# Slice loads ahead of unit loads, the own scans at the end, and a rearranged output stage in an eight-core hybrid layer

**Profile.** The page is one execution under the profiler, slowest core; times in us unless marked ns, Lnnn a source line. Parts: engine busy times, 40 slices in busy tenths (PEclk is TensorE's granted clock), DMA queues, the critical chain, the costliest instruction groups (busy, mean ns, idle before and its releaser), DMA issues.

```text
span 686.7 us, 9812 instructions; the slowest of 8 cores (672.7 to 686.7 us)
## 1 busy us (share of the span) xinstructions
PE 547.0 (80%) x3810; PEld 483.8 (70%) x3810; DVE 475.4 (69%) x863; ACT 355.4 (52%) x564; POOL 156.9 (23%) x73
## 2 busy tenths in 40 slices
PE   2667999759899639485595998744899999999993
PEld 1217999747788428284573886633899999999992
DVE  2499299486747972949678598797456666666664
ACT  3526663644559481835628368344555555555533
POOL 0060361530001000000000000050645555555510
PEclk9966999979999958897887999985899999999998
DMA  8997585860007151505314359030456655655501
GB/s 254 343 331 245 173 208 150 196 214 1 1 1 246 31 172 43 214 5 210 153 63 165 118 190 352 4 123 1 130 178 185 184 184 183 185 185 185 184 1 61
DMA packets 24974, 103.93 MB, mean 151 GB/s; under 512 B 2528, under 2 KB 6624, under 8 KB 21856
## 3 DMA queue, kind: packets, MB, share of 16 engines
q1 hardware_dynamic: 22912, 95.97, 42.8%
q10 hardware_dynamic: 2016, 7.34, 3.9%
HBM read 99.09 MB, written 1.05 MB: 146 GB/s over the span
## 4 chain that ended last, share of the span: by engine, by line
PE 55%; DVE 24%; DMA 10%; ACT 8%; issue 2%; SPq 0%; POOL 0%; DVEq 0%; ACTq 0%
PE psum L1126 18%; PE psum L1139 9%; PE psum L1004 9%; DMA wmod_rest<-in_w_mod 7%; PE psum L896 4%; PE psum L1035 3%; PE psum L1015 3%; DMA x_own<-in_x_own 3%; PE psum L982 2%; PE psum L961 2%; DVE x_own L1190 2%; DVE gated_input L1451 1%; DVE xc L1327 1%; PE psum L924 1%; DVE x L1639 1%
## 5 line engine op out<-in xcount | busy, mean ns | idle before, releaser
L546 POOL TENSOR_TENSOR stream_lo<-stream_raw,stream_hi 128x1024 fp32r<-128x1024 f32 x44 | 106.3, 2439 | 335.6 <-ACT stream_hi L795 335.6
L1126 PE MATMUL psum<-h_hi,stream_hi 128*128 128x258 f32 x352 | 101.8, 289 | 8.0 <-DVE h_lo L1678 7.9
L1126 PE MATMUL psum<-h_lo,stream_hi 128*128 128x258 f32 x352 | 100.8, 286 | 0.0
L1126 PE MATMUL psum<-h_hi,stream_lo 128*128 128x258 f32 x352 | 100.7, 286 | 0.0
L1695 DVE TENSOR_TENSOR act<-silu_gate,conv_val 128x256 f32<-128x256 f32 x22 | 43.5, 1975 | 53.9 <-ACT silu_gate L838 53.8
L1126 PEld LDWEIGHTS psum<-h_hi,stream_hi 128*128 128x128 f32 x352 | 67.8, 193 | 9.6 <-issue 8.6
L795 ACT ACTIVATE stream_hi<-stream_raw 128x1024 fp32r<-128x1024 f32 x66 | 67.1, 1051 | 11.8 <-PE psum L1139 11.3
L1126 PEld LDWEIGHTS psum<-h_lo,stream_hi 128*128 128x128 f32 x352 | 68.3, 194 | 0.0
L1126 PEld LDWEIGHTS psum<-h_hi,stream_lo 128*128 128x128 f32 x352 | 67.8, 193 | 0.0
L1004 PE MATMUL psum<-x_unit_hi,wxr_hi 128*128 128x256 f32 x224 | 65.8, 294 | 0.0
L1004 PE MATMUL psum<-x_unit_lo,wxr_hi 128*128 128x256 f32 x224 | 64.5, 288 | 0.0
(11 more groups left out here) (297 smaller groups left out, 1429.1 us busy)
## 6 DMA issues: line engine op xcount, KB each, us to landing
stream_raw<-in_stream SPq DMA_DIRECT2D x66, 512.0 KB, 4.2
wmod_rest<-in_w_mod SPq DMA_DIRECT2D x8, 2048.0 KB, 8.9
win_raw<-in_w_in SPq DMA_DIRECT2D x14, 512.0 KB, 6.9
x_tokens<-in_x_tokens ACTq DMA_DIRECT2D x14, 512.0 KB, 6.2
x_unit<-in_x_units SPq DMA_DIRECT2D x7, 1024.0 KB, 10.6
wmod<-in_w_mod SPq DMA_DIRECT2D x3, 2048.0 KB, 28.1
gate_w<-in_gates SPq DMA_DIRECT2D x11, 512.0 KB, 4.9
x_own<-in_x_own SPq DMA_DIRECT2D x4, 1046.0 KB, 12.7
```

Source lines behind the costliest of these rows:

```text
L546: nc.gpsimd.tensor_tensor(s_lo[c][:], s_raw[raw_at(n)][:], s_hi[c][:].bitcast(F32), ALU.subtract).then_inc(s_slo["pool"], 1)
L1126: mm = pe.matmul(psum[:, bank, 0:EXT], w_part[c][:, kt, :], x_part[:, kt, :], start=(kt == 0 and w_part is s_hi and x_part is h2_hi), stop ...
```

**Starting point.**

| | us |
|---|---|
| median of 3 runs | 693.86 |
| the runs | 688.43, 693.86, 697.42 |
| the profiled execution | 688.55 |
| span of its slowest core (core 0) | 686.7 |
| spans of the other cores | 672.7 to 685.5 |
| busy in the span: PE, DVE, ACT, POOL | 547.0, 475.4, 355.4, 156.9 |
| mean granted TensorE clock | 0.903 |

**Computes.**

```python
sh1, sc1, g1, sh2, sc2, g2 = adaln(c, w_mod[l], b_mod[l])        # silu(c) @ w_mod, six slices of 1024
h = modulate(rms_norm(x, norm1_g[l]), sh1, sc1)
out_l, _ = token_mixer(h, hc, ...)
x = x + g1 * out_l
x = x + g2 * conv_ffn(modulate(rms_norm(x, norm2_g[l]), sh2, sc2), w_up[l], ffn_conv_w[l], ffn_conv_b[l], w_down[l])
return rms_norm(x, final_g)

# recurrence, for both directions d, first over the context, then over the latent tokens
r = sigmoid(xr @ w_a + b_a);  i = sigmoid(xr @ w_i + b_i)
log_a = -LRU_C * r * softplus(-lam);  a = exp(log_a)
u = sqrt(-expm1(2.0 * log_a)) * (i * xr)
h_t = a_t * h_(t-1) + u_t
rnn_l = gelu(xg) * (h_forward + h_backward)
out_l = concat([rms_norm(rnn_l, gn_rnn), rms_norm(a_l, gn_attn)]) @ w_out
```

**Change tried.**

1. **SP**: in each step the load of slice j+1 is issued first, ahead of `x_unit` j+2 and the gate weights.
2. **Decay rates**: `SCALED` and its two column tiles go. VectorE multiplies the rates of passes 4 to 8 too (20 more instructions of 128x256), and ScalarE's tanh and exp wait for them, one instruction for each pass instead of four.
3. **Own scans**: `own_part` goes. Behind the last state VectorE makes, for each of the four tiles, the forward scan, the backward scan, their sum and the product with gelu, and releases the tile.
4. **Output stage**: the reciprocal roots come from ScalarE's square root and a reciprocal on VectorE. The sum of the recurrent squares stands one group of products earlier on TensorE. The low parts of stream tiles 8, 9 and 10 are made by VectorE in this stage; tile 11 is GpSimd's, and waits until h2 is done; the slots are turned by four (`cut_at`). The last two squares of x1 are summed on TensorE. The shift of h2 moves to ScalarE, with two semaphores (`s_h2sh`, `s_edge`) between the scale, the shift, the masking of the two edge columns, and the cut.

The diff, cut to its core:

```diff
-SCALED = range(4, 9)
-RATED = [sum(q not in SCALED for q in range(p + 1)) for p in range(N_PASS)]
...
-LO_BY = [None if k == "out" else "pool" if k in "gv" else "dve" for k, n in STREAM]
+FIRST_POOL = OUTS + 3
+LO_BY = [None if k == "out" else "pool" if k in "gv" and i >= FIRST_POOL else "dve" for i, (k, n) in enumerate(STREAM)]
...
-    return (n - OUTS) % CUT_RING
+    return (n - OUTS + EARLY) % CUT_RING
...
                 for j in range(UNITS):
+                    load_mod2(j + 1)
                     if j + 2 < UNITS:
                         load_unit(j + 2)
                     for p in STEP_PASSES[j]:
                         if p + GATE_RING < N_PASS:
                             load_gates(p + GATE_RING)
-                    load_mod2(j + 1)
...
# GpSimd, stream_lo
-                    if n < OUTS + EARLY:
-                        pool.wait_ge(s_used, n - EARLY + 1)
+                    if n == FIRST_POOL:
+                        pool.wait_ge(s_h2lo, KD)
...
# ScalarE
                 def rate_tanh(p):
-                    if p in SCALED:
...
-                    act.wait_ge(s_s, RT * RATED[p])
+                    act.wait_ge(s_s, RT * (p + 1))
                     act.activation(t[:, :, 0:n], r[:, :, 0:n], ACT.Tanh, scale=LRU_C / 2).then_inc(s_tanh, 1)
...
+                for n in range(OUTS, OUTS + 2):
+                    stream_hi(n)
                 act.wait_ge(s_mms, 2)
-                estimate_rstd(rst[:], rst_v[:], s_mrt, 1)
-                for n in range(OUTS, OUTS + EARLY):
+                act.activation(rst[:], rst_v[:], ACT.Sqrt).then_inc(s_mrt, 1)
+                for n in range(OUTS + 2, OUTS + EARLY):
                     stream_hi(n)
...
-                for kt in range(KD):
-                    act.wait_ge(s_h2, kt + 1)
-                    act.activation(h2_hi[:, kt], sq1[:, kt], ACT.Copy).then_inc(s_h2hi, 1)
+                for i in range(KD + 1):
+                    if i < KD:
+                        act.wait_ge(s_h2, i + 1)
+                        act.activation(sq1[:, i], sq1[:, i], ACT.Identity, bias=mod2[:, KD + i:KD + i + 1]).then_inc(s_h2sh, 1)
+                    if i >= 1:
+                        kt = i - 1
+                        act.wait_ge(s_edge, kt + 1)
+                        act.activation(h2_hi[:, kt], sq1[:, kt], ACT.Copy).then_inc(s_h2hi, 1)
...
# TensorE
-                    if k == 2:
+                    if k == 1:
                         pe.wait_ge(s_half, 5)
                         square_sums(psum[:, 4, 0:EXT], 2, s_msum)
...
-                pe.matmul(psum[:, 0, 0:EXT], ones[:], ssm[:], start=True, stop=True).then_inc(s_x1sum, 1)
+                pe.matmul(psum[:, 0, 0:EXT], ones[:], ssm[:], start=True, stop=False)
+                for m in (KD - 2, KD - 1):
+                    pe.wait_ge(s_x1sq, m + 1)
+                    mm = pe.matmul(psum[:, 0, 0:EXT], ones[:], sq1[:, m], start=False, stop=(m == KD - 1))
+                mm.then_inc(s_x1sum, 1)
...
# VectorE
                 def decay_rate(p):
-                    if p in SCALED:
-                        return
...
-                    own_part(j)
                     convolve(2 + j)
...
+                y, y_b = i_ring
+                for t in range(RT):
+                    w = slice(1, EXT)
+                    v.did(dve.tensor_tensor_scan(y[:, t, w], a_own[0][:, t, w], u_own[0][:, t, w], h_f[:, t:t + 1], ALU.mult, ALU.add))
+                    w = slice(0, EXT - 1)
+                    v.did(dve.tensor_tensor_scan(y_b[:, t, w][:, ::-1], a_own[1][:, t, w][:, ::-1], u_own[1][:, t, w][:, ::-1], h_b[:, t:t + 1], ALU.mult, ALU.add))
+                    v.settle()
+                    v.did(dve.tensor_tensor(y[:, t], y[:, t], y_b[:, t], ALU.add))
+                    v.settle()
+                    dve.tensor_tensor(y[:, t], y[:, t], gel[:, t], ALU.mult).then_inc(s_rnn, 1)
...
+                stream_lo(OUTS)
                 mean_mix(1)
-                dve.wait_ge(s_mrt, 3)
-                v.did(rstd(rst[:], rst_v[:], rst_t[:], rooted=False))
+                stream_lo(OUTS + 1)
+                dve.wait_ge(s_mrt, 2)
+                v.did(rstd(rst[:], rst_v[:], rst_t[:]))
...
+                    if n == EXT:
+                        stream_lo(OUTS + 2)
+                    dve.wait_ge(root, 1)
+                    v.did(rstd(rst[:, 0:n], rst_v[:, 0:n], rst_t[:, 0:n]))
```

120 lines of the change are left out of this document (30 added, 90 removed).

**Estimate beforehand.** After the matrix products, late w_mod slices bound the unit steps, with VectorE next. Gains of 47.4 us up to 359.1 and 3.0 in the output stage, less 0.1, make 50.3: 638.2 or 643.5, forecast 641, range 630 to 655.

**After the run.** The edit saved 6.8% of the run time.

The changed kernel takes 646.5 us (median of four runs, 644.3 to 646.8) against 695.6 us before (688.4 to 732.4): a ratio of 0.932, 95% interval 0.924 to 0.940. Its profiled execution took 646.56 us, with a span of 644.8 us on the slowest core, core 2 (before: 688.55, and 686.7 on core 0). The cores now end closer together, from 638.4 to 644.8 us (672.7 to 686.7 before). In some executions, of either kernel, TensorE's granted clock stands at 0.81 for long stretches, and how much of this there is differs from chip to chip; ratios given with an interval leave out executions that this lengthened on one half of the chip alone, and the one of 732.4 us.

What follows compares the result with a forecast made beforehand.

Steps and rivals of the forecast that it cites:

- the 636.4 that the sum leaves: Whole kernel: the summed forecast gain of 50.3 us taken from the profiled span of 686.7 us.
- Order of the transfers, steps 0 to 5: Unit steps: the wait for w_mod slices goes, VectorE then sets the step; gain up to there 47.4 us.
- rivals 1 and 2: Unit steps: loads stay late, 652 us, chance 0.11; or the wait moves whole to x_unit, 691 us, chance 0.05.
- TensorE stays ahead of VectorE: Unit steps: TensorE at 17.5 us a step stays ahead of VectorE's 18.2.
- Own scans: Behind the last state: scans, add and product for four tiles and two small copies, 8.75 us for 3.3: +5.5.
- Sum of squares one group of products earlier: Output stage, sum of squares to mean: VectorE's 3.41 us wait on TensorE goes, 4.2 us become 2.1: -2.1.
- The output stage: Last state to h2: its terms together save 3.0 us, with ends at 7.5 and 0.7.
- x1 and h2: Output stage: x1 adds and squares -7.9, two squares on TensorE +0.9; h2's shift on ScalarE -0.8 (-1.4 to +0.5).
- Feed-forward stage unchanged: Stage after h2, TensorE alone, 168 us at 0.99 of the clock: no change expected, 2 us kept for the range.
- a slice under 0.95 of the clock: Feed-forward stage: a sign that would show the prediction wrong.
- rival 4: Feed-forward stage: TensorE loses its pauses, granted clock falls; slower, 713 us at a clock of 0.70; chance 0.03.

**Why the prediction came out as it did.**

The 646.5 us lie near the forecast 641, but two misses of opposite sign stand behind that: the steps gave more than was booked, and TensorE's clock took more back. On cores of another chip that keep 1.00 in the feed-forward stage the changed kernel ends at 627.8 to 632.2 us, below the 636.4 that the sum leaves of the span of 686.7; core 2 there has its last state at 385.4, h2 40.3 after it, and 206.5 us from h2 to the end.

*Order of the transfers, steps 0 to 5: right.* The wait went whole, VectorE took over as what is late next, and the kernel with the order alone and the one with the scans put back into the steps gave these to within 0.3 us of their sums. The gain is 49.9 instead of 47.4: 1.5 of the difference because the restart reached VectorE's own end of step 0, which I had left to the range, and 1.0 in the steps. The landing of 10.2 us and x_unit behind a waiting issue cost nothing, as forecast: rivals 1 and 2 are out, since TensorE waits for no transfer.

*TensorE stays ahead of VectorE: right at 1.00 only.* The margin, 17.5 against 18.2, is 0.4 us a step in the windows after, and at 0.81 TensorE sets steps of 19 to 20 us (core 6).

*Own scans: right in the term, less in effect.* 11.2 us to the last sum of squares instead of 5.34, +5.9 for +5.5. But the late sum hides the wait of 3.41 us that the term of the sum of squares was to remove; those 2.1 us came from the scans, not from the move.

*Sum of squares one group of products earlier: the number came out by luck, and the step behind it failed.* From the last square to the mean it is 1.84 us instead of 4.20, a gain of 2.4 for the 2.1 booked. But it is 1.84 with the sum in either place: the late scans had removed the wait, and the move brings nothing. I wrote that the sum "now stands one group of products earlier and these are long done". They are, and so TensorE stands idle: it pauses 1.9 to 3.7 us ahead of the sum, on every core of the first profile; behind the pause the granted clock is 0.50 (core 2), the 48 products take 13.3 to 14.1 us and not 10.6, and x1 is done 2.9 us later than with the sum moved back. Not every such pause does this, as the rows above show. The output stage gave 0.3 us, not 3.0; with the sum moved back it gives 43.5 - 40.3 = 3.2, on every core, on another chip.

*x1 and h2: right in sum, by two misses that cancel.* The adds of x1 take 0.76 a pair, none 4.17, as forecast, and with the sum moved back h2 follows 40.3 us after the last state in place of the 40.5 that the terms leave. Of this, first add to second mean gives 6.3 and not 7.0: the two products that TensorE took over for VectorE cost 1.93 us, at 0.50 behind a pause of 4.2 (core 0), where 0.9 was booked. The shift on ScalarE gives 1.7 and not 0.8 (8.57 us become 6.88), more than the low end of its own bounds.

*Feed-forward stage unchanged: missed, as a size.* The term was 0, the slowest core paid 8.3 us, and "a slice under 0.95 of the clock" stood among the signs that the prediction would be wrong. It is rival 4's event, a fall of the clock, at 0.81 in half of the stage, far from the 0.716 over all of it at which it would have decided. Its reason, the pauses that the steps lose, is not shown: on a chip where both kernels were profiled, both pay, and the kernels with the order put back and with the scans in the steps have the stretches too. The first profile of the kernel before has none on any core. Whether the denser steps set the stretch off in the first profile of the changed kernel was not settled.

**What to carry to other kernels.**

Ahead of a wait, look at what the engine would otherwise do in it: a small product placed one group earlier came no sooner, and in the first profile it cost some 2.9 us, because the engine behind the wait came back at half its clock; on some cores of others the clock did not fall, and it cost nothing. When a queue's order is mended, the gain ends at the next engine's busy time; summed from the windows of before, part by part, that time was right to about 1%. And a span of the slowest core is compared after a look at every core's clock: the same stage differs here by 10 us between cores of one execution, which run the same program.

**What the runs showed of the hardware.**

The granted clock of 0.81 is neither of the two levels, 1.2 and 2.4 GHz. In the first profile of the changed kernel it stood on cores 0 to 5 from about 373 to 537 us and on cores 6 and 7 from about 254 to 413, once, some 160 us long each; elsewhere it came in pieces of about 4 to 15 us, with stretches at 1.00 between, or through nearly all of the feed-forward stage. With a clock 19% lower TensorE's products followed each other 12% more slowly (133 ns from one to the next, 89 us by 670, in place of 119, 82 us by 689).
